# Attention: the place of the key rotation between two row maxima in VectorE's order

**Profile.** The page is one execution under the profiler, slowest core; times in us unless marked ns, Lnnn a source line. Parts: engine busy times, 40 slices in busy tenths (PEclk is TensorE's granted clock), DMA queues, the critical chain, the costliest instruction groups (busy, mean ns, idle before and its releaser), DMA issues.

```text
span 2317.6 us, 63757 instructions; the slowest of 8 cores (2290.9 to 2317.6 us)
## 1 busy us (share of the span) xinstructions
PE 2032.0 (88%) x22795; PEld 1159.7 (50%) x22795; DVE 1267.8 (55%) x2111; ACT 1001.2 (43%) x2275; POOL 622.2 (27%) x804
## 2 busy tenths in 40 slices
PE   2788999877557899999999997789999999999998
PEld 1455444333224666566666665545444455555443
DVE  3565665787545777768878785443343422222222
ACT  5466676555324665556666664311222311111111
POOL 0344233343312434443434433210001011111000
PEclk9999999988777998989999997789999999999999
DMA  9822613531120001340110005560433265553132
GB/s 234 196 104 102 125 48 71 131 105 46 46 65 24 21 16 31 39 59 20 44 33 14 20 8 96 93 132 15 128 100 83 92 101 58 58 61 44 67 115 82
DMA packets 152175, 169.64 MB, mean 73 GB/s; under 512 B 74524, under 2 KB 120220, under 8 KB 151232
## 3 DMA queue, kind: packets, MB, share of 16 engines
q1 hardware_dynamic: 66848, 122.27, 17.0%
q0 software_dynamic: 85024, 43.29, 15.6%
HBM read 157.95 MB, written 50.88 MB: 90 GB/s over the span
## 4 chain that ended last, share of the span: by engine, by line
PE 70%; DVE 10%; issue 7%; DMA 4%; ACT 4%; POOL 3%; DVEq 0%; SPq 0%; ACTq 0%; POOLq 0%
PE ps L1265 26%; PE ps L2772 13%; PE ps L2650 8%; PE ps L2815 7%; PE ps L477 6%; DVE t_nr L751 3%; PE ps L2635 2%; POOL t_kb L708 2%; DMA t_Axst<-x 2%; ACT t_Pq L640 1%; PE ps L1396 1%; PE ps L507 1%; DVE t_t2k L737 1%; PE ps L2419 1%; DMA num_scr<-t_nr 1%
## 5 line engine op out<-in xcount | busy, mean ns | idle before, releaser
L1265 PE MATMUL ps<-t_hc,t_Wr 128*128 128x512 bf16 (+1 forms) x864 | 215.0, 396 | 20.3 <-DMA t_bo<-bo 16.3
L477 PE MATMUL ps<-t_W,t_hT 128*128 128x512 bf16 x768 | 193.3, 402 | 6.0 <-ACT t_Vr L676 2.1
L2874 DVE TENSOR_TENSOR t_actT<-t_sgl,ps 128x410 bf16<-128x410 f32 (+1 forms) x110 | 64.0, 582 | 233.3 <-PE ps L2772 233.3
L640 ACT ACTIVATE t_Pq<-ps,t_nm 128x256 bf16<-128x256 f32 (+1 forms) x384 | 158.8, 441 | 46.9 <-DVE t_mx L759 23.3
L2772 PE MATMUL ps<-t_hF,t_WG 128*128 128x410 bf16 (+1 forms) x880 | 170.9, 336 | 1.1 <-DMA t_WG<-w_gate 1.0
L2772 PE MATMUL ps<-t_hF,t_WU 128*128 128x410 bf16 (+1 forms) x880 | 170.9, 336 | 0.0
L2815 PE MATMUL ps<-t_Wd,t_actT 128*128 128x512 bf16 (+1 forms) x748 | 161.8, 379 | 0.0
L2824 ACT ACTIVATE t_sgl<-ps 128x410 f32<-128x410 f32 (+1 forms) x110 | 56.5, 514 | 239.4 <-PE ps L2772 239.4
L649 ACT COPY t_Pk<-ps 128x1024 bf16<-128x1024 bf16 (+1 forms) x96 | 82.4, 859 | 145.7 <-PE ps L527 145.7
L1265 PEld LDWEIGHTS ps<-t_hc,t_Wr 128*128 128x128 bf16 (+1 forms) x864 | 79.8, 101 | 118.3 <-issue 41.3
L1978 DVE TENSOR_TENSOR t_NW<-ps,t_NW 128x512 bf16<-128x512 f32 x128 | 88.3, 690 | 89.4 <-ACT t_NW L1913 64.7
(11 more groups left out here) (377 smaller groups left out, 4333.3 us busy)
## 6 DMA issues: line engine op xcount, KB each, us to landing
t_hc<-hT_scr SPq DMA_DIRECT2D x12, 1024.0 KB, 8.9
kv_p<-t_kv SPq DMA_DIRECT2D x21, 512.0 KB, 2.7
num_scr<-t_nr SPq DMA_DIRECT2D x32, 264.0 KB, 3.0
t_nr<-num_scr SPq DMA_DIRECT2D x16, 528.0 KB, 3.8
t_Axst<-x SPq DMA_DIRECT2D x16, 512.0 KB, 12.6
t_Rx<-x SPq DMA_DIRECT2D x16, 512.0 KB, 5.0
x_scr<-t_Rx SPq DMA_DIRECT2D x16, 512.0 KB, 3.3
t_Yx<-x_scr SPq DMA_DIRECT2D x16, 512.0 KB, 4.4
```

What stands on the lines that cost most here:

```text
L477: ins = pe.matmul(pb[M1_ if j == 1 else M0_], lhsT=hT[:, kc, tok0:tok0 + d * 127 + 1:d], rhs=W3[k % 2][j][:, kc, :], start=(kc == 0), stop ...
L640: ins = a.activation(out=Pq[u][:, hh, c0:256], in_=pb[4 + 2 * u + hh % 2][:, hh // 2 * 256 + c0:hh // 2 * 256 + 256], func=AF.Exp, scale=0 ...
L1265: return pe.matmul(out, lhsT=lhsT, rhs=rhs, start=start, stop=stop, skip_group_check=True)
```

**Timings so far.**

| | before |
|---|---|
| time, median of 3 runs | 2321.18 us (2313.4 to 2487.71) |
| profiled execution | 2319.11 us; span of the slowest core 2317.6 us |
| busy: PE / DVE / ACT / POOL | 2032.0 (88%) / 1267.8 (55%) / 1001.2 (43%) / 622.2 (27%) |
| chain that ended last, by engine | PE 70%, DVE 10%, issue 7%, DMA 4%, ACT 4%, POOL 3% |
| attention, 73 to 222 us, dilation 16 | PE busy 130.98 of 149.00, DVE 91.14, ACT 90.77, PEclk 1.00 |
| attention, 222 to 380 us, dilation 4 | PE busy 144.99 of 158.00, DVE 101.52, ACT 106.63, PEclk 1.00 |
| attention, 412 to 600 us, dilation 1 with merge | PE busy 146.46 of 188.00, DVE 145.31, ACT 104.72, PEclk 0.87 |

**Task.**

```python
q, k = rope(q, pos), rope(k, pos)          # rotation of each head's two halves
# streams of every dilation-th position, in blocks of 128; keys: the block before and the own one
s = einsum('bgnqhd,bgnkhd->bgnhqk', qb, kb) * HEAD_DIM ** -0.5
s = where(valid, s, -inf); m = max(s); p = exp(s - m); den = sum(p)
o = einsum(p / den, vb); lse = m + log(den)
# over the groups
alpha = softmax(stack(lses)); o_a = sum(alpha * stack(outs))
```

**Patch.** In VectorE's program of the attention stage the rotation of block t's keys now stands between the first and the second half's maxima of block t-1, where it stood behind both. Its waits (the key projection, and GpSimd's last sum of keys) move with it. Nothing else is changed.

```diff
@@ B_vector
                     B_max_vec(v, t - 1, 0)
                 if 2 * NB <= t - 3 < NQ:
                     B_merge1_vec(v, t - 3)
-                if 0 <= t - 1 < NQ:
-                    B_max_vec(v, t - 1, 1)
                 if t < NQ:
                     v.wait_ge(*BP.to("proj", t, 1))
                     if t:
                         v.wait_ge(*(BG.to("k32", t - 1) if kept(t - 1) else BG.to("kb", t - 1)))
                     B_rope_vec(v, 128, pb[M1_], tab, t1k[:], t2k[:], "ropek", t)
+                if 0 <= t - 1 < NQ:
+                    B_max_vec(v, t - 1, 1)
                 if 2 * NB <= t - 3 < NQ:
                     B_merge2_vec(v, t - 3)
```

**Predicted.** The change was taken to act only in the attention stage's 48 blocks, through the value copy that starts the next projection. Terms of +21, +18 and +8 gave +47, 2368 us; 4 for the clock made 2372, between 2350 and 2396.

**Effect.** Run time went up by 4.1%.

The changed kernel takes 2415.91 us (median of 6 runs) against 2321.85 us for the kernel before: a ratio of 1.041, 95% interval 1.0375 to 1.0446. It is 94 us slower. Slower by about 2% was forecast; it is 4%. One of the six runs of each kernel was in a slower state of the chip (2487.71 and 2553.0 us) and is left out of the ratio.

The account below looks back on a forecast made before the run.

Parts of the forecast that it names:

- later maximum, 16 blocks of dilation 16: First group, keys one block wide: the maximum takes 0.68 us; estimated +0.9 us each, within +18 for twenty such blocks.
- later maximum, 16 blocks of dilation 4: Second group: twelve full blocks at +1.8 us, together +21; its other blocks, with keys one block wide, at +0.9 each.
- three blocks at the start of dilation 1: Start of the third group: given no term of their own, counted among sixteen merging blocks at +0.5 us each.
- the value copy, not the keys, decides when the next block starts: Attention blocks: the next projection starts once ScalarE has copied the values; strongest opposite case, keys' transposes hold it: 2307 us.
- Making the keys ready 1.5 us earlier: Sixteen merging blocks: VectorE comes late, the projection is long done, so keys would come 1.5 us earlier.
- a full block of dilation 4 loses 1.8 us because the maximum had filled a wait: Middle group: VectorE idles until the key projection ends; half 1's exponentials start at 311.55 instead of 309.76, +1.8 us.
- The 0.9 us forecast for a small block: Twenty blocks of the first two groups, keys one block wide: estimated +0.9 us each, +18 in all.
- The price of the clock: First two groups, granted 1.00: if they fall in part to the lower level, projections take longer; 4 us added.
- the scaling behind the maximum takes its usual time: Blocks with keys one block wide: 0.68 us for the maximum, +0.9 us estimated each; no term for a longer scaling.
- The merging blocks: Sixteen blocks: the value copy moves back by 0.8 us and ends last, behind the keys' transposes; +0.5 each, +8.

**Why the forecast had the direction right and the size wrong.**

A full block has 256 keys, a small one 128. The sixteen blocks of dilation 16, all small, are the first group; those of dilation 4, four of them small, the second; those of dilation 1 the third.

The main cause of the 94 us: VectorE's second row maximum used to run while TensorE was still computing the key projection, in time that cost nothing. Rotating the keys first means that VectorE waits for that projection and takes the maximum afterwards; ScalarE's exponentials of that half, the value copy behind them and the next block's projection all come later, and TensorE's longer wait also lowers its clock. With the value copy moved ahead of those exponentials, and nothing else changed, the first group took 157.0 us instead of 197.2 (150.2 before the change), the second 180.1 instead of 199.5 (157.5 before). So 40 of the 47 us and 19 of the 42 passed through that copy, the lower clock behind it included. In full blocks the late maximum then holds the next scores by way of the copy of the transposes. The whole kernel took 1.0116 of the time of before instead of 1.041, but part of that is a gain of its own: its third group was 12.6 us shorter than before the change.

What the 93.2 us between the two profiled executions consist of, from the time between successive query rotations:

| part | forecast | measured |
|---|---|---|
| later maximum, 16 blocks of dilation 16 | 14 | 15.7 |
| later maximum, 16 blocks of dilation 4 | 25 | 28.5 |
| GpSimd holding the scaling, dilation 16 | 0 | 8.8 |
| TensorE's lower clock, first two groups | 4 | 36 |
| three blocks at the start of dilation 1 | 1.5 | 9.8 |
| the merging blocks behind them (measured: twelve) | 6.5 | 0.7 |
| start of the stage, and all behind it | 0 | -6.3 |

The 36 are the difference that eight unused matmuls, added to TensorE's wait in each of the first 32 blocks, made in the two groups (22.5 and 13.5 us). The 8.8 are 16 times 0.55 us: a small block took 10.62 us with the unused matmuls and the hold, and 10.07 with GpSimd's sum put behind the scaling. The 15.7 and 28.5 are what the kernel with the unused matmuls still has over the one before, 24.5 and 28.5, without the 8.8.

Two of these rows are not independent. With GpSimd's sum put behind the scaling, and no matmul added, the first group took 168.2 us instead of 197.2: 29 us came back, where the hold by itself is 8.8, and the granted clock was 0.98 instead of 0.85. So most of the 22.5 us of the first group came with the early sum. By the hold or by the shape of the wait, no run tells: the later sum also turned TensorE's one wait of about 2.4 us into two, of 1.26 and 0.83. In the second group that kernel's clock stayed low (0.93), and it was 4.9 us shorter, so most of the 13.5 us there have another source, the waits behind the full blocks' later maximum.

- **That the value copy, not the keys, decides when the next block starts: right.** In the blocks of dilation 16 and 1 TensorE's projections waited 70.5 us instead of 6.0, most of it (45.0) for that copy. Making the keys ready 1.5 us earlier bought nothing in the first two groups.
- **That a full block of dilation 4 loses 1.8 us because the maximum had filled a wait: right.** At the full clock these blocks went from 10.20, 9.71 and 9.33 us to 12.09, 11.60 and 11.17: +1.8 to +1.9 each, in the kernel with the unused matmuls. Some luck was in the 1.8: the forecast took 1.35 us for the maximum with its scaling, which with its other terms puts the start of half 1's exponentials at 311.40 instead of 309.76, 1.64 us later; it wrote 311.55, 1.8 us later. The two take 1.5 us (367.93 to 369.45 in the changed kernel). The 0.9 us forecast for a small block was 1.07.
- **The price of the clock: wrong, 4 us forecast, 36 measured.** This is the step that failed. The forecast saw that the merging blocks, with their gaps, were granted 0.87, and that gaps would appear elsewhere, but took only a token for it. The trace of the kernel before had a price for more. In its merging blocks the eight matmuls of a query projection took about 3.1 us, where in the first two groups they took 1.9:

```profile
493.54 3.10 PE L477 MATMUL ps<-t_W,t_hT 128*128 128x512 bf16 x8
```

In the changed kernel's blocks of dilation 16 TensorE's wait before the next projection grew from almost nothing (0.07 us) to about 2.4, and the seven recorded matmuls of that projection took 2.3 to 3.2 us instead of 1.7. With what else ran at the lower clock, the 22.5 us are 1.4 a block on average, more than the 1.07 of the later maximum. The page "TensorE: Matmul & The Clock Gate" of the Trainium skill, section "What's actually happening", says that a gate passes either 1.2 or 2.4 GHz to the array, depending on how busy it has been. The traces agree: 1.00 in both groups before, 0.85 and 0.92 after, and 1.00 again once unused matmuls filled the wait.
- **That the scaling behind the maximum takes its usual time: wrong in small blocks.** The forecast's sum has 0.68 us for the maximum and no term for a longer scaling. But the key rotation is what GpSimd waits for; once it stands directly ahead of the maximum, GpSimd's 1.27 us sum runs over the scaling, and the scaling, a 128x4 operation, takes 0.73 us instead of 0.17 and ends together with the sum. The kernel before had this behind the query rotation 20 times; it was there to be seen. The Trainium skill, page "SBUF — State Buffer", section "Who interferes with whom", says that VectorE's `tensor_scalar` can need the port pair that it shares with GpSimd, and that whoever comes second waits for the whole instruction. The trace agrees: the scaling ended at 156.67, the sum at 156.65. In full blocks the maximum takes 1.22 us and GpSimd's sum is nearly over by then: the scaling of 369.25 ends 0.02 us behind it (369.43) as well, and takes 0.20.
- **The merging blocks: the mechanism right, the net wrong.** The forecast had the keys' transposes end last before (452.98 us, the value copy at 452.63) and the copy last after, for +0.5 us a block. The copy did become the last, as these lines of the changed kernel show:

```profile
579.60 0.39 PE L554 MATMUL ps<-t_identb,t_kb 128*128 128x128 bf16 x4
...
581.25 0.60 ACT L676 CAST t_Vr<-ps 128x512 bf16<-128x512 f32 x1
...
582.21 3.19 PE L477 MATMUL ps<-t_W,t_hT 128*128 128x512 bf16 x7 [2.22 <-ACT t_Vr L676]
```

That block took 14.7 us instead of 13.6, but six of the twelve took 13.19 or less. The window over the twelve, before and then after:

```profile
415.14:582.29 167.15, 131.99 (x963) 62.43 (x964) 129.62 (x235) 92.77 (x267) 65.92 (x48) 0.88 0.31 89
```

```profile
516.44:684.27 167.83, 120.75 (x951) 58.91 (x962) 123.97 (x235) 93.62 (x267) 66.17 (x48) 0.94 0.23 72
```

In sum +0.7 us, with the clock up from 0.88 to 0.94. That the better clock paid for the later copy there is an inference; no run separates the two. The three blocks ahead of them, which run like those of dilation 4, lost 9.8 us and had been counted among the merging ones at 0.5 each. That is a second, smaller miss of the sum: the rotation of the keys stands ahead of the maximum there too, and no merging work makes VectorE late. The lower clock there is in the 9.8.

The forecast range ended at 2396 us. The part of it built on the order of the work was within 5 us for the first two groups (44 measured, 39 forecast); it was too narrow because the reaction of the clock and of GpSimd to the new waits was left nearly at zero.

**What to carry to other kernels.**

Before an operation of one engine is moved ahead of another, ask what each of the two waits for: an operation that is always ready and runs inside another's wait is free, and putting the waiting one first can place its whole length on the path. Price a new TensorE wait twice, once for its length and once for the matmuls behind it at the lower clock; here a wait of some two microseconds in a block of nine cost 1.4 more on average (22.5 us over sixteen blocks). And look at what an operation releases on a neighbouring engine: a released GpSimd sum landed on VectorE's next small operation.

**What the runs showed of the hardware.**

- With one wait of TensorE of about 2.4 us and one of 0.4 to 0.6 in each block of 11 to 13 us, the first group was granted 0.85 of the full clock. With waits of about 1.25 and 0.83 us in blocks of 10.07 us it was granted 0.98; with eight unused matmuls in the long wait, 1.00.
- 256 matmuls whose result nobody reads made the kernel some 28 us faster (1.0288 against 1.041 of before).
- A VectorE `tensor_scalar` on 128x4 fp32 elements takes 0.17 us alone. Beside a GpSimd `tensor_tensor` (1.27 us) it ended 0.02 us behind that one: it took 0.73 us where the GpSimd operation had started 0.56 us before it, and 0.20 where that had started 1.09 us before. The row maximum from PSUM (0.68 us) beside the same GpSimd operation kept its length.
